# x*sigmoid(x) as one ScalarE function in layer norm, shared expert and experts of a conv, pool and MoE layer

**Profiler page.** How to read it: one execution, slowest core, us unless ns; L and a number is a source line. 1 busy time by engine, 2 the same in 40 slices (tenths; PEclk the granted TensorE clock), 3 DMA queues, 4 the chain that set the end, 5 groups by cost and what they waited for, 6 DMA issues and landing times.

```text
span 1868.7 us, 32562 instructions
## 1 busy us (share of the span) xinstructions
PE 1743.7 (93%) x8044; PEld 1402.5 (75%) x8045; DVE 1363.6 (73%) x1593; ACT 904.5 (48%) x1097; POOL 798.3 (43%) x658
## 2 busy tenths in 40 slices
PE   7899999998899999878999989999999999999997
PEld 5788888886788777657777777777777777777786
DVE  7999999914865347848677878777778778777554
ACT  5110011023600223457666767666667667666665
POOL 3357677753655450044344434434433444444100
PEclk9999999998999999889999999999999999999999
DMA  4111112221233443389888999999889999987532
GB/s 151 51 45 46 55 45 79 101 96 62 104 126 120 135 148 106 132 286 362 247 279 247 313 329 294 295 290 331 274 238 325 295 314 308 316 271 224 156 105 76
DMA packets 118199, 363.39 MB, mean 194 GB/s; under 512 B 23696, under 2 KB 40208, under 8 KB 109968
## 3 DMA queue, kind: packets, MB, share of 16 engines
q1 hardware_dynamic: 70608, 276.58, 40.6%
q0 software_dynamic: 28608, 69.55, 16.3%
q10 hardware_dynamic: 18944, 16.78, 2.7%
HBM read 323.98 MB, written 76.85 MB: 214 GB/s over the span
## 4 chain that ended last, share of the span: by engine, by line
PE 59%; issue 10%; DVE 10%; ACT 6%; DMA 6%; ACTq 1%; POOLq 1%; POOL 1%; DVEq 1%; SPq 0%
PE bank L123 10%; PE bank L124 10%; PE bank L125 10%; DMA xg<-h_rows,cur 4%; PE bank L1126 4%; DVE dn_lo L1872 3%; PE bank L1132 3%; PE bank L1127 3%; ACT gu_hi L1446 3%; PE bank L1103 3%; PE bank L1102 3%; PE bank L1107 3%; PE bank L1208 2%; PE bank L1206 2%; PE bank L1207 2%
## 5 line engine op out<-in xcount | busy, mean ns | idle before, releaser
L1867 DVE TENSOR_TENSOR gu_lo<-gu_raw,gu_hi 128x1024 fp32r<-128x1024 f32 x260 | 307.7, 1224 | 27.8 <-ACT gu_hi L1446 26.1
L815 POOL DMA_INDIRECT acc_rows<-y,cur x98 | 181.7, 1854 | 332.3 <-ACT y L1442 309.6
L123 PE MATMUL bank<-x_hi,w_hi 128*128 128x512 f32 x768 | 302.9, 394 | 11.6 <-ACTq L1280 6.3
L125 PE MATMUL bank<-x_hi,w_lo 128*128 128x512 f32 x768 | 300.1, 391 | 0.0
L124 PE MATMUL bank<-x_lo,w_hi 128*128 128x512 f32 x768 | 300.0, 391 | 0.0
L1591 DVE SCALAR_TENSOR_TENSOR bank<-a_buf,c_w_dw,bank 128x1024 f32<-128x1024 f32 x232 | 276.8, 1286 | 0.0
L1446 ACT CAST gu_hi<-gu_raw 128x1024 fp32r<-128x1024 f32 x260 | 260.4, 1055 | 0.0
L1102 PE MATMUL bank<-gu_hi,xh 128*128 128x512 f32 x512 | 206.1, 402 | 0.0
L1103 PE MATMUL bank<-gu_lo,xh 128*128 128x512 f32 x512 | 201.1, 393 | 0.0
L1107 PE MATMUL bank<-gu_hi,xl 128*128 128x512 f32 x512 | 195.1, 401 | 0.0
L1126 PE MATMUL bank<-dn_hi,hth 128*128 128x512 f32 x392 | 160.9, 411 | 28.3 <-DVE dn_lo L1872 23.5
(11 more groups left out here) (316 smaller groups left out, 3306.1 us busy)
## 6 DMA issues: line engine op xcount, KB each, us to landing
gu_raw<-in_w_gu SPq DMA_DIRECT2D x256, 512.0 KB
dn_raw<-in_w_dn SPq DMA_DIRECT2D x64, 1024.0 KB
w_raw<-in_w_mix SPq DMA_DIRECT2D x60, 512.0 KB, 3.4
acc_t<-acc_rows SPq DMA_DIRECT2D x16, 512.0 KB, 5.1
first_x<-in_x SPq DMA_DIRECT2D x8, 512.0 KB, 8.0
ga_d<-stage ACTq DMA_DIRECT2D x8, 512.0 KB, 2.6
gb_d<-stage ACTq DMA_DIRECT2D x8, 512.0 KB, 2.6
gb_in<-gb_d SPq DMA_DIRECT2D x8, 512.0 KB, 4.1
```

What stands on the lines that cost most here:

```text
L123: nc.tensor.matmul(o, wh[:, cols], x_hi[:, k, t], start=(i == 0), stop=False)
L125: last = nc.tensor.matmul(o, wl[:, cols], x_hi[:, k, t], start=False, stop=(i == len(ks) - 1))
L1867: nc.vector.tensor_tensor(gl[s][:, w], rg[s][:, w], gh[s][:, w], ALU.subtract).then_inc(gu_split, 1)
```

**Starting point.**

| what | value |
|---|---|
| device time, median | 1871.96 us |
| span of the profiled execution | 1868.7 us |
| TensorE matmul busy | 1743.7 us (93%) |
| VectorE busy | 1363.6 us (73%) |
| ScalarE busy | 904.5 us (48%) |
| TensorE busy in 1100 to 1400 us (experts) | 281.46 of 300 us |
| VectorE, ScalarE busy in 1100 to 1400 us | 225.99, 202.86 us |
| expert `sgm` product L1859, and `hid` product L1862 | 64 each, 30.6 and 27.2 us |
| `sgm` product L1847, and `hid` product L1850 of the 64-token blocks | 33 each, 15.7 and 13.8 us |
| layer norm's last product L1623 | 8, 14.4 us |
| shared expert's product L1749 | 2, 2.4 us |
| ScalarE sigmoid L1438 in the expert loop | 64, mean 477 ns |

**Computes.**

```python
a = conv_val * sigmoid(conv_gate)
a = causal_depthwise_conv(a, w_dw, b_dw)                # 31 taps
a = silu(layer_norm(a, g_cln, b_cln))                   # swish 1
a = a @ w_conv_out + b_conv_out
...
h = rms_norm(x, g_ffn)
shared = (silu(h @ w_s_gate) * (h @ w_s_up)) @ w_s_down # swish 2, D_SHARED = 256
# 64 experts, 8 for each token, D_EXPERT = 256, gates g = score / sum of scores * 2.5
hb = silu(xb @ w_e_gate[e]) * (xb @ w_e_up[e])          # swish 3
yb = (hb @ w_e_down[e]) * g
acc[tok] += yb
```

**Change tried.** ScalarE's function is Silu in place of Sigmoid at three places. What VectorE did to multiply by x goes, in the experts as one operation of two, with the gates (`den`) multiplied by the token's inverse norm once and not twice. In layer norm ScalarE writes its result in place. The two `split_*` functions get a wait on `hidden` before the gates are overwritten.

```diff
-            def sigmoid_of(k):
+            def swish_of(k):
                 act.wait_ge(scaled, k + 1)
-                if k >= 2:
-                    act.wait_ge(swished, k - 1)
-                else:
-                    act.wait_ge(added, KC - 1)
-                nc.scalar.activation(act_tmp[:, k % 2], conv[:, k], ACT.Sigmoid, bias=b_cln[:, k:k + 1]).then_inc(sig, 1)
+                nc.scalar.activation(conv[:, k], conv[:, k], ACT.Silu, bias=b_cln[:, k:k + 1]).then_inc(swished, 1)
...
-                nc.scalar.activation(sgs[:], gs[f][:], ACT.Sigmoid).then_inc(sg_made, 1)
+                nc.scalar.activation(sgs[:], gs[f][:], ACT.Silu).then_inc(sg_made, 1)
...
-                nc.scalar.activation(sgm[:], G_P[q][:, 0:FF], ACT.Sigmoid, scale=gate[q][:, 0:1]).then_inc(sigmoided, 1)
+                nc.scalar.activation(sgm[:], G_P[q][:, 0:FF], ACT.Silu, scale=gate[q][:, 0:1]).then_inc(swished_g, 1)
...
-            def swish(k):
-                dve.wait_ge(sig, k + 1)
-                nc.vector.scalar_tensor_tensor(out=conv[:, k], in0=conv[:, k], scalar=b_cln[:, k:k + 1],
-                                               in1=act_tmp[:, k % 2], op0=ALU.add, op1=ALU.mult).then_inc(swished, 1)
-
-            scale(0)
-            for k in range(1, KC):
+            for k in range(KC):
                 scale(k)
-                swish(k - 1)
-            swish(KC - 1)
...
-            step(v.tensor_tensor(den[:], den[:], inv8[:], ALU.mult))
...
                 dve.wait_ge(shared_read, 2 * f + 2)
-                dve.wait_ge(gs_made, f + 1)
-                step(v.tensor_tensor(us[:, f], us[:, f], gs[f][:], ALU.mult))
                 dve.wait_ge(sg_made, f + 1)
                 v.tensor_tensor(us[:, f], us[:, f], sgs[:], ALU.mult).then_inc(us_made, 1)
...
             def split_rows(q, b, e):
                 wait_at(dve, flipped, b + 2, g)
+                wait_at(dve, hidden, b + 1, g)
...
             def split_less(b, e):
                 wait_at(dve, flipped, b + 2, g)
+                wait_at(dve, hidden, b + 1, g)
...
             def hide(q, b):
-                wait_at(dve, sigmoided, b + 1, g)
+                wait_at(dve, swished_g, b + 1, g)
                 wait_at(dve, gate_kept, b + 1, g)
-                nc.vector.scalar_tensor_tensor(out=sgm[:], in0=G_P[q][:, 0:FF], scalar=gate[q][:, 1:2], in1=sgm[:],
-                                               op0=ALU.mult, op1=ALU.mult).then_inc(half, 1)
-                wait_at(dve, half, b + 1, g)
-                nc.vector.tensor_tensor(hid[:], G_P[q][:, FF:2 * FF], sgm[:], ALU.mult).then_inc(hidden, 1)
+                nc.vector.scalar_tensor_tensor(out=hid[:], in0=G_P[q][:, FF:2 * FF], scalar=gate[q][:, 1:2], in1=sgm[:],
+                                               op0=ALU.mult, op1=ALU.mult).then_inc(hidden, 1)
```

More of the change, by code:

```diff
@@ L359, in build @@
     square = m.at("square", o, [P, 2, S], F32)
-    act_tmp = m.at("act_tmp", o, [P, 2, S], F32)
     c_sum = m.at("c_sum", o + 8 * KB, [P, S], F32)
@@ L499, in build @@
             sem(n) for n in ("summed", "meaned", "centred", "squared", "added", "varied"))
-        rooted, inverse, scaled, sig, swished = sem("rooted"), sem("inverse"), sem("scaled"), sem("sig"), sem("swished")
+        rooted, inverse, scaled, swished = sem("rooted"), sem("inverse"), sem("scaled"), sem("swished")
         a_rounded, a_low = sem("a_rounded"), sem("a_low")
@@ L532, in build @@
         flipped, x_rounded, x_split = sem("flipped"), sem("x_rounded"), sem("x_split")
-        upped, sigmoided, half, hidden = sem("upped"), sem("sigmoided"), sem("half"), sem("hidden")
+        upped, swished_g, hidden = sem("upped"), sem("swished_g"), sem("hidden")
         h_flipped, h_rounded, h_split, downed, y_read = (
@@ L1297, in _ @@
             for k in range(4):
-                sigmoid_of(k)
+                swish_of(k)
             evict(38)
@@ L1360, in round_weights, with shared_swish @@
                 nc.scalar.copy(w_hi[:, s], raw[:, s]).then_inc(w_rounded, 1)
-            def shared_sigmoid(f):
+            def shared_swish(f):
                 act.wait_ge(gs_made, f + 1)
@@ L1384, in _ @@
             nc.scalar.copy(sdn_hi[:], sdn_raw[:]).then_inc(sdn_rounded, 1)
-            shared_sigmoid(0)
+            shared_swish(0)
             take_up(2)
@@ L1388, in _ @@
             take_up(3)
-            shared_sigmoid(1)
+            shared_swish(1)
             def scale_lanes(n):
@@ L1425, in keep_lows, with swish_less @@
                 nc.scalar.copy(low_sum[0:LESS, :], G_P[2][LESS:P, :]).then_inc(lows_kept, 1)
-            def sigmoid_less(n):
+            def swish_less(n):
                 wait_at(act, folded, n, g)
-                nc.scalar.activation(sgm[0:LESS, :], g_sum[0:LESS, 0:FF], ACT.Sigmoid, scale=gate[2][0:LESS, 0:1]).then_inc(sigmoided, 1)
+                nc.scalar.activation(sgm[0:LESS, :], g_sum[0:LESS, 0:FF], ACT.Silu, scale=gate[2][0:LESS, 0:1]).then_inc(swished_g, 1)
             def round_hidden(b):
@@ L1433, in round_hidden, with swish_gate @@
                 nc.scalar.copy(hth[:], H_T).then_inc(h_rounded, 1)
-            def sigmoid(q, b):
+            def swish_gate(q, b):
                 wait_at(act, gate_kept, b + 1, g)
                 wait_at(act, upped, b + 1, g)
-                nc.scalar.activation(sgm[:], G_P[q][:, 0:FF], ACT.Sigmoid, scale=gate[q][:, 0:1]).then_inc(sigmoided, 1)
+                nc.scalar.activation(sgm[:], G_P[q][:, 0:FF], ACT.Silu, scale=gate[q][:, 0:1]).then_inc(swished_g, 1)
             def read_y(q, b):
@@ L1476, in _ @@
                     round_next(range(2))
-                    sigmoid(s, b)
+                    swish_gate(s, b)
                     with act.If(more > 1):
@@ L1488, in _ @@
                             keep_lows(bj)
-                            sigmoid_less(behind + j)
+                            swish_less(behind + j)
                             with act.If(j < more - 1):
@@ L1845, in hide_less @@
             def hide_less(b):
-                wait_at(dve, sigmoided, b + 1, g)
-                nc.vector.scalar_tensor_tensor(out=sgm[0:LESS, :], in0=g_sum[0:LESS, 0:FF], scalar=gate[2][0:LESS, 1:2], in1=sgm[0:LESS, :],
-                                               op0=ALU.mult, op1=ALU.mult).then_inc(half, 1)
-                wait_at(dve, half, b + 1, g)
-                nc.vector.tensor_tensor(hid[0:LESS, :], g_sum[0:LESS, FF:2 * FF], sgm[0:LESS, :], ALU.mult).then_inc(hidden, 1)
+                wait_at(dve, swished_g, b + 1, g)
+                nc.vector.scalar_tensor_tensor(out=hid[0:LESS, :], in0=g_sum[0:LESS, FF:2 * FF], scalar=gate[2][0:LESS, 1:2],
+                                               in1=sgm[0:LESS, :], op0=ALU.mult, op1=ALU.mult).then_inc(hidden, 1)
             def split_hidden(b):
```

**Outcome.** The kernel now needs 0.79% less time.

| | before | after |
|---|---|---|
| device time, median (range), 4 runs each | 1871.86 us (1867.94 to 1872.28) | 1857.67 us (1853.56 to 1859.82) |
| ratio, 95% interval | | 0.9921 [0.9901, 0.9941] |
| span of the profiled execution | 1868.7 us | 1858.1 us |
| VectorE busy | 1363.6 us | 1308.1 us |
| TensorE matmul busy | 1743.7 us | 1746.4 us |

What follows compares the result with a forecast made beforehand. TensorE, busy in 93% of the span, was taken to bound the kernel nearly everywhere, with VectorE the chain in the router. Experts 8, layer norm 1.5 and router 2.4 summed to 12 us saved, so 1860 us, range 1848 to 1869 us.

Steps and rivals of the forecast that it cites:

- the experts' term: Expert loop: TensorE's 26 waits for the low down weights shrink by at most 15 us, of which 8 us counted.
- layer norm's: End of layer norm: ScalarE's eviction of the last chunk moves from 502.16 to about 500.8 us, for 1.5 us.
- the router's: Router, where VectorE is the chain: the shared expert's product of 1.24 us goes twice, for about 2.4 us.
- the forecast 50 us: Expert loop: VectorE sheds about 50 us of work over 64 experts and 33 small blocks.
- The new wait: Expert loop: VectorE's wait on the hidden tile gives back some 0.1 us in a small block.
- Table loads: Layer norm: loads between Sigmoid and Silu fall in front of waits and are hidden; the sum held none for the loop.
- The forecast's strongest way to the other side: Expert loop: a table load every turn, about 1.3 us, half hidden, gives 1902 us; slower by over 0.2% had chance 0.07.
- Silu takes what Sigmoid took: ScalarE: an operation with Silu should take the same time as one with Sigmoid; no size in us given.

**Why the prediction came out right, and where it was wrong.**

The forecast was 1860 us, and 1857.7 us was measured. The sum of 12 us for 14.2 us is right partly by chance: the experts' term (8 us) was too high, and layer norm's (1.5 us) and the router's (2.4 us) were too low.

**Main cause.** VectorE's removed products set free three places where TensorE waited for VectorE: the end of layer norm, worth 6.1 us in the traces; VectorE's chain in the router, 4.8 us; and the experts' gating, the rest of the 14.2 us (14.2 - 6.1 - 4.8), about 3 us with the tail. The 3 us are a net of two larger things: one operation less, worth 15.4 us where it was put back, and the wait that came with it, 12.6 us where it was added alone. Added up over the kernels that show them, that is 1871.9 - 6.1 - 4.8 - 15.4 + 12.6 = 1858.2 us, for 1857.7 us measured. Layer norm's part alone took the kernel from 1871.5 to 1866.8 us. The experts' part alone, with ScalarE's table set up ahead of the loop, took it from 1871.5 to 1864.1 us (of which the trace puts 2.6 us ahead of the loop, where only a step of 0.2 us was removed).

**Experts, forecast 8 us: right mechanism, size too high.** The step was that TensorE's 26 waits of 0.9 us for the low part of the down weights, which VectorE splits behind the gating, would shrink by at most 15 us, with part of that going into waits for gathered rows. In two executions of the whole change, these waits fell from 23.5 us to 11.1 and 12.7 us, and those for gathered rows rose from 16.5 us to 23.3 and 19.7 us. TensorE's idle time in the loop fell by 4.6 and 5.5 us. That is the term's size; the loop as a whole varies more than that with the granted clock, being 923.5 us in one execution and 915.4 us in another. VectorE's busy time in the loop fell by 36.4 us (694.1 to 657.7 us), and not by the forecast 50 us; nothing in the sum hung on that.

**The new wait, forecast at 0.1 us in a small block: too low.** The operation that writes the hidden tile now reads the gates itself, so VectorE waits for its end before it overwrites them for the next block. With these waits alone added to the kernel before, the gate copy came 0.23 us later in each of 33 small blocks and the split behind it 0.27 us later, and the kernel took 1883.5 us, 12.6 us more. In the whole change, setting that wait one block earlier gave 1856.4 us against 1857.8 us, no clear difference. Both fit one picture, in which TensorE's small block waits for the later of VectorE's split and the gathered rows, so that time moves between the two waits. The waits alone added 11.8 us to those on VectorE and took 5.4 us from those for gathered rows, and idle time rose by 5.4 us (the rest of the loss is matmuls at a lower clock, whose cause is open). With the wait set one block earlier in the whole change, the waits on VectorE were 4.2 and 6.3 us shorter than in its two profiled executions, those for gathered rows 4.6 and 8.2 us longer, and idle time 1.8 and 0.9 us shorter. So the removed operation is worth more than the 3 to 5 us that show: putting an operation in its place cost 15.4 us, and it also pays for the wait that came with it.

**Layer norm, forecast 1.5 us: wrong in one step.** The forecast was that ScalarE's last eviction in layer norm, at 502.16 us, could move up only to about 500.8 us. I took 500.7 us, where TensorE fell idle, for the end of the chunk that ScalarE evicts. TensorE had ended that chunk at 495.1 us (L125) and run the pooling branch's products since (L928 to L930, timeline of TensorE in the kernel before):

```profile
494.90 0.39 PE L125 MATMUL bank<-x_hi,w_lo 128*128 128x512 f32 x1
495.12 0.39 PE L928 MATMUL bank<-q_hi,wp_hi 128*128 128x512 f32 x1
...
500.34 0.39 PE L930 MATMUL bank<-q_hi,wp_lo 128*128 128x512 f32 x1
506.11 0.77 PE L123 MATMUL bank<-x_hi,w_hi 128*128 128x512 f32 x1 [5.38 <-DVE x_lo L1633]
```

VectorE's queue of scalings and products was what held the eviction. With the products gone, the eviction came forward by 6.9 us, to 495.23 us, TensorE's wait fell from 5.4 to 1.4 us, and a second gain was not in the sum at all: after the wait of 5.4 us, TensorE's next ten matmuls started 0.43 us apart, at a granted clock of 0.50, and then 0.23 us apart; after the wait of 1.4 us, at a granted clock of 1.00, they start 0.23 us apart from the second on. That is 4.0 + 2.0 us. The Trainium skill, "TensorE: Matmul & The Clock Gate", Part 1, says that the throttled state is the default and activity releases it; this trace agrees, with a granted clock of 0.50 in 505 to 510 us, behind the idle stretch, 0.95 in 510 to 515 us and 1.00 in 515 to 520 us, TensorE being busy throughout the last two.

**Router, forecast 2.4 us: too low.** The shared expert's two products on VectorE and their gaps are 2.5 us, as forecast. With them went 0.2 us for the step on the gates, 0.7 us of VectorE's wait for the list products, and 1.3 us of TensorE's wait for the first gathered rows, 6.1 to 4.8 us. Why the last got shorter isn't settled. It varies by itself: with the experts' part alone, which takes only the 0.2 us step from the router, it was 4.0 us. About 1 us of the 4.8 us is scatter too, since with the router unchanged it took 90.4, 89.5 and 89.1 us in three kernels, and with the whole change 85.6 and 85.9 us.

**Table loads, forecast as hidden in layer norm and absent from the loop: right, but by a condition that I didn't see.** The loop is free of loads only if ScalarE enters it with the table with which it ends a turn. The whole change keeps that, as the shared expert's Silu runs just before. With the experts' part alone, 64 loads of 1283 ns stood in the loop and the kernel took 1905.7 us; a Silu of one column ahead of the loop took them all away, and 41.6 us with them. The forecast's strongest way to the other side, a load in every turn for 42 us, is thus real where the experts are changed without the shared expert.

**Silu takes what Sigmoid took:** 478 against 477 ns in the experts.

**What to carry to other kernels.**

Before crediting a removed operation, ask what TensorE waits for next: here the small block's wait passed from VectorE to the gathered rows, so idle time fell by 5 us of a possible 15. Price what comes with the change as well: a wait of 0.23 us, added alone in 33 blocks, cost 12.6 us. Change ScalarE's function on both sides of a hardware loop or on neither, and look for table loads inside the loop; one tiny activation ahead of it can set the table. When a wait's end is worked out from where TensorE fell idle, check which matmuls ran last: they need not be the ones that the evicting engine waits for.

**What the runs showed of the hardware that I had not expected.**

- **The program's table loads follow the state at the loop's head.** With a different table at the entry than at the end of a turn, each turn of two experts had two loads of 1283 ns, one ahead of its first rounding copy and one ahead of its first Sigmoid or Silu, and the second expert had none. The loop took 960.3 us (Silu inside, Sigmoid ahead) and 975.8 us (the other way round), and 918.2 us with the table set up. The Trainium skill, "ScalarE activation tables: per-element evaluation and per-set limits", Table sets in the compiler and the runtime, says that the back end places loads per block. The trace agrees with that, and shows what it costs in a loop. The Trainium skill, "ScalarE: Activation LUTs", What ACT_TABLE_LOAD costs, gives about 1283 ns for the load itself; each of these took 1283 ns.
- **The loop's length depends on the granted clock from one execution to the next.** For the same kernel the same matmuls were busy for 858.9 us at a mean clock of 0.99 and for 866.1 us at 0.97, with idle times of 56.5 and 57.4 us. One profile can hide or double a gain of 5 us.
- **VectorE's time for one shape varied, and the long ones stood beside GpSimd's work.** Layer norm's scaling of 128 x 1024 took 1275 to 3421 ns in the kernel before. The first two, from 460.57 us, took 2.48 us together, with GpSimd idle until 462.81 us; the one at 482.21 us took 3.42 us, while GpSimd ran an operation on two tensors (481.30 to 484.55 us). That the two engines hold each other up was not tested here.
